# A hybrid encoder step on eight cores: input tiles, norms and the output are moved among the feed forwards' matmuls

**Profile.** How to read it: one execution, slowest core, us unless ns; L and a number is a source line. 1 busy time by engine, 2 the same in 40 slices (tenths; PEclk the granted TensorE clock), 3 DMA queues, 4 the chain that set the end, 5 groups by cost and what they waited for, 6 DMA issues and landing times.

```text
span 2211.5 us, 33082 instructions; the slowest of 8 cores (2200.2 to 2211.5 us)
## 1 busy us (share of the span) xinstructions
PE 1840.7 (83%) x11794; PEld 983.2 (44%) x11941; DVE 801.8 (36%) x1858; ACT 631.3 (29%) x1229; POOL 206.3 (9%) x287
## 2 busy tenths in 40 slices
PE   1569989999987959978897964887899899999954
PEld 1324434555533434665776431333344344554532
DVE  3222231332124978634955322333322221221133
ACT  0221230211023323666677014253211301111033
POOL 5001100010004201100110000000001100100000
PEclk9679989999987979998999976898899999999976
DMA  9416653647033603983667047110385813454012
GB/s 127 131 20 77 89 78 53 134 59 108 2 45 124 89 12 146 197 127 49 83 83 201 1 84 126 19 20 1 37 112 77 123 23 55 62 73 72 1 67 95
DMA packets 214563, 170.43 MB, mean 77 GB/s; under 512 B 29236, under 2 KB 198196, under 8 KB 213876
## 3 DMA queue, kind: packets, MB, share of 16 engines
q0 software_dynamic: 164512, 103.55, 34.8%
q1 hardware_dynamic: 49892, 64.75, 10.3%
HBM read 233.18 MB, written 33.59 MB: 121 GB/s over the span
## 4 chain that ended last, share of the span: by engine, by line
PE 70%; DVE 10%; DMA 8%; ACT 6%; issue 5%; DVEq 0%; ACTq 0%; SPq 0%; another core or an unknown queue 0%; POOLq 0%
PE pp L599 15%; PE pp L571 14%; PE pp L578 14%; PE pp L1703 5%; PE pp L810 3%; PE pp L2519 3%; PE pp L480 2%; ACT sq L457 2%; PE pp L2108 2%; DVE s5xt L1217 2%; DMA xstg<-xp 2%; PE pp L2069 2%; DMA s5small<-ssm_log_dt 2%; PE pp L705 1%; DVE yn L489 1%
## 5 line engine op out<-in xcount | busy, mean ns | idle before, releaser
L571 PE MATMUL pp<-xn,wg 128*128 128x512 bf16 (+1 forms) x1721 | 360.1, 349 | 16.6 <-ACT sg L620 12.1
L578 PE MATMUL pp<-xn,wu 128*128 128x512 bf16 (+1 forms) x1731 | 356.6, 346 | 1.5
L599 PE MATMUL pp<-h,wd 128*128 128x512 bf16 (+1 forms) x1729 | 327.5, 350 | 3.8 <-DVE h L654 1.7
L654 DVE TENSOR_TENSOR h<-pp,sg 128x512 bf16<-128x512 f32 (+1 forms) x220 | 134.3, 611 | 494.8 <-PE pp L578 456.6
L620 ACT ACTIVATE sg<-pp 128x512 bf16<-128x512 f32 (+1 forms) x220 | 117.2, 533 | 509.3 <-PE pp L571 506.4
L571 PEld LDWEIGHTS pp<-xn,wg 128*128 128x128 bf16 x1760 | 160.0, 98 | 184.4 <-issue 20.9
L599 PEld LDWEIGHTS pp<-h,wd 128*128 128x128 bf16 x1760 | 158.6, 99 | 172.0 <-issue 9.2
L578 PEld LDWEIGHTS pp<-xn,wu 128*128 128x128 bf16 x1760 | 159.3, 98 | 166.5 <-issue 0.7
L2168 ACT ACTIVATE P<-pp 128x512 bf16<-128x512 f32 (+1 forms) x352 | 182.7, 584 | 70.7 <-PE pp L2069 30.7
L457 ACT ACTIVATE sq<-hT 128x512 bf16<-128x512 f32 (+1 forms) x200 | 102.5, 556 | 261.8 <-DVE hT L666 174.7
L480 PE MATMUL pp<-sq,onesb 128*128 128x512 bf16 (+2 forms) x202 | 92.2, 480 | 81.0 <-ACT sq L457 77.7
(11 more groups left out here) (299 smaller groups left out, 1939.1 us busy)
## 6 DMA issues: line engine op xcount, KB each, us to landing
wg<-w_ffn_gu POOLq DMA_DIRECT2D x44, 512.0 KB, 6.0
wu<-w_ffn_gu POOLq DMA_DIRECT2D x44, 512.0 KB, 7.9
wd<-w_ffn_d POOLq DMA_DIRECT2D x8, 2816.0 KB, 26.0
hT<-hsc SPq DMA_DIRECT2D x4, 2176.0 KB, 20.4
xstg<-xp SPq DMA_DIRECT2D x16, 512.0 KB, 4.5
ktok<-ck POOLq DMA_DIRECT2D x16, 512.0 KB, 10.2
vtc<-cv POOLq DMA_DIRECT2D x16, 512.0 KB, 7.9
yp<-yst SPq DMA_DIRECT2D x16, 512.0 KB, 2.6
```

What stands on the lines that cost most here:

```text
L571: m = e.matmul(pg[:, 0:w], lhsT=gv[:, kc, j * 128:(j + 1) * 128], rhs=self.fm(self.xn, kc, c0 - s0, c1 - s0, nc_), start=kc == 0, stop=kc ...
L578: m = e.matmul(pu[:, 0:w], lhsT=uv[:, kc, j * 128:(j + 1) * 128], rhs=self.fm(self.xn, kc, c0 - s0, c1 - s0, nc_), start=kc == 0, stop=kc ...
L599: m = e.matmul(pt[:, 0:w], lhsT=wv[:, hc, o * 128:(o + 1) * 128], rhs=self.fm(self.h1, hc, c0 - s0, c1 - s0, nc_), start=hc == 0, stop=hc ...
L654: e.tensor_tensor(out=self.fm(self.h1, hc, c0 - s0, c1 - s0, s1 - s0), in0=self.ps[2 * r + 1][:, 0:w], in1=self.sg[r][:, 0:w], op=ALU.mult ...
```

**Starting point.**

| | us |
|---|---|
| median of 3 runs | 2208.49 (2207.43 to 2211.81) |
| the profiled execution, own time | 2213.06 |
| its span on the slowest core (core 4) | 2211.5 |
| spans of the eight cores | 2200.2 to 2211.5 |
| TensorE busy | 1840.7 (83% of the span) |
| VectorE busy | 801.8 (36%) |
| ScalarE busy | 631.3 (29%) |
| mean granted clock, by core | 0.909 to 0.922 |

**Task.**

```
h = x + 0.5 * SwiGLU_1(rmsnorm(x, g_ffn1))
u, q, k, v = rmsnorm(h, g_mix) @ w_in
h = h + concat(GLU(S5(u)), DiffAttn(q, k, v)) @ w_out
h = h + CrossAttn(rmsnorm(h, g_cross), rmsnorm(mem, g_mem)) @ w_co
x = h + 0.5 * SwiGLU_2(rmsnorm(h, g_ffn2))
y = rmsnorm(x, g_final)
```

**Change tried.**

1. **Start.** SyncE asks for three input tiles first (three buffers instead of two), then loads the gains as rows of a 48 x 128 tile without waits (TensorE turns it once, VectorE copies it), then tiles 3 to 10, lambda, the S5 parameters without waits, then tiles 11 to 16. Tiles 0 to 7 are turned in two pairs of banks; the norm of block 0 stands after tile 5 on TensorE, and in ScalarE's and VectorE's order after tile 3; the norm of block 1 after tile 7. Then the first feed forward starts. Tiles 8 to 16 are turned after the pairs with n = 1, 3, ... 17 of part 0.
2. **S5 parameters.** The log_dt loads now count in d_prm, and TensorE's turn of the parameters, ahead of the first pair, waits for all six. ALiBi rows leave in 11 transfers instead of 21.
3. **Feed forward.** Each half of w_d is loaded once per feed forward (the first half with hp = 5 for f = 1, hp = 1 for f = 2), none for part 1. Downs go block by block, in each block both halves.
4. **Projection 3** goes block by block in banks 4 and 5; the norms of blocks 0 and 1 for the second feed forward are made within it (sums after feature chunk 4 of blocks 1 and 2, scaling chunk by chunk in blocks 2 and 3). POOL asks for the first weights of f = 2 after the last scores of the cross attention.
5. **End.** There is no final stage. After given downs of the last part (n = 0 to 7, 9, 11, ... 21: one tile; n = 23: two) TensorE turns a token tile of hT itself; ScalarE squares both halves in PSUM with a running sum, VectorE adds, ScalarE takes Ln and Exp of one column, VectorE scales by this column and a broadcast g_final into one of three staging tiles, SyncE stores.

The diff, cut to its core:

```diff
     def sync_program(self, e):
+        self.sp_load_x(e, 0, 3)
         self.sp_consts(e)
-        self.sp_load_x(e)
+        self.sp_load_x(e, 3, 11)
         self.sp_attn(e)
         self.sp_s5_small(e)
+        self.sp_load_x(e, 11, 17)
...
     def sp_consts(self, e):
         G = self.G
         for i, nm in enumerate(NORMS):
-            e.dma_start(out=self.gains[:, 8 * i:8 * i + 8], in_=self.W[nm].rearrange("(k p) -> p k", p=128),
-                        allow_slow_non_contiguous=True).then_inc(G["d_gc"].sem, G["d_gc"].up(i))
-            G["d_gc"].wait_ge(e, i)
+            e.dma_start(out=self.grow[8 * i:8 * i + 8, :], in_=self.W[nm].rearrange("(k p) -> k p", p=128)
+                        ).then_inc(G["d_gc"].sem, G["d_gc"].up(i))
+
+    def pe_consts(self, e):
+
+        G = self.G
+        G["const_dve"].wait_ge(e, "idb")
+        G["d_gc"].wait_ge(e, len(NORMS) - 1)
+        e.transpose(self.ps[6][:, 0:48], self.grow[0:48, :], self.idf[0:48, 0:48]).then_inc(G["s_tr"].sem, G["s_tr"].up("gains"))
...
+    def sp_load_x(self, e, i0, i1):
+        G = self.G
+        for i in range(i0, i1):
+            g = G["d_x%d" % (i % 3)]
+            if i >= 3:
+                G["x_tr"].wait_ge(e, (i - 3, 1))
             src = self.xp[i * 128:(i + 1) * 128, :] if i < 16 else self.xs[:, :]
-            e.dma_start(out=self.xstg[i % 2][:, :], in_=src).then_inc(g.sem, g.up(i))
-
-    def pe_load_x(self, e):
-        G = self.G
-        G["const_dve"].wait_ge(e, "idb")
-        for i in range(17):
-            G["d_x%d" % (i % 2)].wait_ge(e, i)
-            for half in range(2):
-                if i >= 1:
-                    G["x_put_act" if half else "x_put_dve"].wait_ge(e, i - 1)
-                for j in range(4):
-                    kc = half * 4 + j
-                    t = e.transpose(self.ps[half][:, j * 128:(j + 1) * 128],
-                                    self.xstg[i % 2][:, kc * 128:(kc + 1) * 128], self.idf[:, :])
-                    if j == 3:
-                        t.then_inc(G["x_tr"].sem, G["x_tr"].up((i, half)))
...
+    def pe_load_x(self, e):
+        G = self.G
+        G["const_dve"].wait_ge(e, "idb")
+        self.pe_x(e, 0)
+        self.pe_consts(e)
+        for i in range(1, 6):
+            self.pe_x(e, i)
+        self.pe_norm(e, ("f", 1, 0), 512)
+        self.pe_x(e, 6)
+        self.pe_x(e, 7)
+        self.pe_norm(e, ("f", 1, 1), 512)
...
+        for b, (c0, c1) in enumerate(TB[:2]):
+            for i in range(4 * b, 4 * b + 4):
+                self.act_x(e, i)
+            G["x_put_dve"].wait_ge(e, 4 * b + 3)
+            G["x_put_act"].wait_ge(e, 4 * b + 3)
+            self.act_norm(e, ("f", 1, b), lambda kc: self.h(kc, c0, c1), c1 - c0)
...
     def dve_load_x(self, e):
         G = self.G
-        for i in range(17):
-            G["x_tr"].wait_ge(e, (i, 0))
-            e.tensor_copy(out=self.x_dst(i, 0), in_=self.ps[0][:, :].rearrange("p (k t) -> p k t", t=128)
-                          ).then_inc(G["x_put_dve"].sem, G["x_put_dve"].up(i))
-
-    def act_load_x(self, e):
-        G = self.G
-        for i in range(17):
-            G["x_tr"].wait_ge(e, (i, 1))
-            e.activation(out=self.x_dst(i, 1), in_=self.ps[1][:, :].rearrange("p (k t) -> p k t", t=128),
-                         func=AF.Copy).then_inc(G["x_put_act"].sem, G["x_put_act"].up(i))
+        for b, (c0, c1) in enumerate(TB[:2]):
+            for i in range(4 * b, 4 * b + 4):
+                self.dve_x(e, i)
+                if i == 0:
+                    self.dve_gains(e)
+            G["x_put_act"].wait_ge(e, 4 * b + 3)
+            G["x_put_dve"].wait_ge(e, 4 * b + 3)
+            self.dve_norm(e, ("f", 1, b), "g_ffn1", lambda kc: self.h(kc, c0, c1),
+                          lambda kc: self.fm(self.xn, kc, c0, c1, SBS[0][1]), c1 - c0)
...
-        return [(half, b, c0, c1, half * 4 + o) for half in range(2) for (b, c0, c1) in self.ffn_blocks(si)
+        return [(half, b, c0, c1, half * 4 + o) for (b, c0, c1) in self.ffn_blocks(si) for half in range(2)
                 for o in range(4)]
+
+    def y_after(self, f, si, n):
+
+        if f == 1 or si == 0 or n >= 8 and n % 2 == 0:
+            return []
+        return [n] if n < 8 else [8 + (n - 9) // 2] if n < 23 else [15, 16]
...
+                if hp == (5 if f == 1 else 1) and si == 0:
+                    if f == 2:
+                        G["p_mm"].wait_ge(e, (3, 7, 4))
                     e.dma_start(out=self.wd[0][:, :].rearrange("p (h n) -> p h n", n=512),
-                                in_=wdv[:, :, 0:512]).then_inc(G["d_wdA"].sem, G["d_wdA"].up((f, si)))
+                                in_=wdv[:, :, 0:512]).then_inc(G["d_wdA"].sem, G["d_wdA"].up(f))
             if si == 1:
-                G["f_down"].wait_ge(e, (f, 0, 1, 1, 7))
-            elif f == 1:
+                continue
+            if f == 1:
                 G["x_tr"].wait_ge(e, (16, 1))
                 G["d_kst"].wait_ge(e, 3)
             e.dma_start(out=self.wd[1][:, :].rearrange("p (h n) -> p h n", n=512),
-                        in_=wdv[:, :, 512:1024]).then_inc(G["d_wdB"].sem, G["d_wdB"].up((f, si)))
+                        in_=wdv[:, :, 512:1024]).then_inc(G["d_wdB"].sem, G["d_wdB"].up(f))
...
+                if f == 1 and si == 0 and self.x_at(n) is not None:
+                    if n == 1:
+                        G["a_lact"].wait_ge(e, 1)
+                    self.pe_x(e, self.x_at(n))
...
+                for i in self.y_after(f, si, n):
+                    self.pe_y(e, i)
...
         for i in range(4):
-            if i:
-                g.wait_ge(e, i - 1)
             e.dma_start(out=dsts[i], in_=srcs[i]).then_inc(g.sem, g.up(i))
-        g = G["d_dt"]
         for gs in range(2):
             src = bass.AP(tensor=W["ssm_log_dt"].tensor, offset=gs, ap=[[0, 64], [2, 16]])
-            if gs:
-                g.wait_ge(e, gs - 1)
             e.dma_start(out=self.S("dt")[64 * gs:64 * gs + 64, :], in_=src, allow_slow_non_contiguous=True
-                        ).then_inc(g.sem, g.up(gs))
+                        ).then_inc(g.sem, g.up(4 + gs))
...
     def pe_s5_params(self, e):
         G = self.G
-        G["d_prm"].wait_ge(e, 3)
-        G["const_dve"].wait_ge(e, "idb")
+        G["d_prm"].wait_ge(e, 5)
+        G["const_dve"].wait_ge(e, "gains")
...
+                m = e.matmul(self.proj_bank(which, n)[:, 0:c1 - c0], lhsT=lhs, rhs=self.proj_src(which, kc, c0, c1), start=kc == 0, stop=kc == KC - 1)
+            m.then_inc(G["p_mm"].sem, G["p_mm"].up((which, oc, bi)))
+            if which == 3 and oc == 4 and bi in (1, 2):
+                self.pe_norm(e, ("f", 2, bi - 1), 512)
+
+    def proj_bank(self, which, n):
+        return self.ps[(4 if which == 3 else 0) + n % 2]
+
+    def proj_tiles(self, which):
+        if which == 3:
+            return [(oc, bi) for bi in range(5) for oc in range(8)]
+        return [(oc, bi) for oc in range(8) for bi in range(5)]
...
+            if which == 3 and bi in (2, 3):
+                self.dve_norm_part(e, ("f", 2, bi - 2), "g_ffn2", oc, self.h(oc, 512 * (bi - 2), 512 * (bi - 1)),
+                                   self.fm(self.xn, oc, 512 * (bi - 2), 512 * (bi - 1), SBS[0][1]))
...
+    def y_bank(self, i, half):
+        return self.ps[2 * (i % 2) + half]
+
+    def y_ready(self, e, i):
+        b = min(i // 4, 4)
+        self.G["f_res"].wait_ge(e, (2, 0 if b < 2 else 1, b, 7))
+
+    def pe_y(self, e, i):
+        G = self.G
+        self.y_ready(e, i)
+        if i >= 2:
+            G["y_put_dve"].wait_ge(e, i - 2)
+        for half in range(2):
+            for j in range(4):
+                t = e.transpose(self.y_bank(i, half)[:, j * 128:(j + 1) * 128], self.h(half * 4 + j, i * 128, (i + 1) * 128), self.idf[:, :])
+        t.then_inc(G["y_tr"].sem, G["y_tr"].up(i))
...
+        for i in range(17):
+            q = self.ysq[i % 2]
+            G["y_tr"].wait_ge(e, i)
+            if i >= 2:
+                G["y_put_dve"].wait_ge(e, i - 2)
+            else:
+                G["f_res"].wait_ge(e, (2, 0, 1, 7))
+            for half in range(2):
+                x = e.activation(out=self.sq[half][:, :], in_=self.y_bank(i, half)[:, :], func=AF.Square, scale=1.0 / 32.0,
+                                 accum_out=q[:, half:half + 1])
+            x.then_inc(G["n_sq"].sem, G["n_sq"].up(("y", i)))
+            G["a_ssq"].wait_ge(e, ("y", i))
+            e.activation(out=q[:, 3:4], in_=q[:, 2:3], func=AF.Ln).then_inc(G["n_ln"].sem, G["n_ln"].up(("y", i)))
+            G["n_ln"].wait_ge(e, ("y", i))
+            e.activation(out=q[:, 3:4], in_=q[:, 3:4], func=AF.Exp, scale=-0.5).then_inc(G["a_rate"].sem, G["a_rate"].up(("y", i)))
+
+    def dve_y(self, e, i):
+        G = self.G
+        q = self.ysq[i % 2]
+        G["n_sq"].wait_ge(e, ("y", i))
+        e.scalar_tensor_tensor(out=q[:, 2:3], in0=q[:, 0:1], scalar=EPS, in1=q[:, 1:2], op0=ALU.add, op1=ALU.add
```

(37 more changed lines are left out.)

230 lines of the change are left out of this document (100 added, 130 removed).

**After the run.** Change in run time: -5.0%.

The changed kernel takes **2100.05 us** (median of 4 runs, 2095.76 to 2101.53) against 2210.15 (2207.43 to 2214.58, with one run more than in the table above): ratio **0.950, 95% interval 0.948 to 0.953**. The forecast was 2095. The profiled execution has an own time of 2098.78 and a span of 2097.2 on core 0, where before it was 2211.5 on core 4. Executions in which the cores of one die took several per cent longer at a lower granted clock are left out of the ratios; experiment 11 keeps one execution of four, and has none.

What follows compares the result with a forecast made beforehand. TensorE bounds the dense stretches, chains of waits the start and end. Gains of 29.5 (start), 11 (projection 3) and 73 (end) sum to 113.5 us, from 2208.5 to 2095 us; range 2068 to 2118.

Steps and rivals of the forecast that it cites:

- The start: Up to the end of the first feed forward's pairs: first gate at 92.5, gain 29.5 us in all.
- The step that chose 43 us: Start: both log_dt loads, issued together, take 43 us, one behind the other, within bounds of 20 and 43.
- the rival I gave 0.12: Start: log_dt's loads overlap, landing in 20 to 25 us, or the norm bounds: 20 less, 2075; chance 0.12.
- Tiles among the pairs: First feed forward: nine tiles turned among the pairs at 1.06 us each give back 9.5 us.
- The Exp of lambda: Second pair of the first feed forward: lambda's Exp with two table loads costs some 0.6 us.
- The weights: First feed forward: w_d's load delays hidden chunk pair 6's weights in POOL's queue, stall 3 us, bounds 0 and 8.
- The cold start: First pairs of the first feed forward: the cold first gate, 3.27 against 1.73 us, is in both kernels.
- The middle: Between start and projection 3: downs by blocks and w_d loaded once change nothing, 0 us either way.
- Projection 3: Projection 3 to the second feed forward: 72 us instead of 83.4, gain 11, bounds 8 and 13.
- The end: Last downs with the final norm's tiles among them: 113 us instead of 185.9, gain 73.
- The rival in which they do: End: the tiles' chains pile up behind the downs, worked off after them, 17 x 2.5 us: about 2125; chance 0.04.
- the rival had a cold group at each return: Turned tiles among dense matmuls: the clock falls at each, 24 x 1.5 = 37 us: 2132; chance 0.06.

Runs made afterwards that it cites:

- experiment 11: Changed kernel with log_dt as a row, w_d late, ssm_d behind tiles, tiles before ALiBi rows, parameters and lambda behind the first pair: 2054.69 us profiled, no ratio.
- experiment 4: Changed kernel with SyncE's wait between the two log_dt loads put back, TensorE still waiting for both: 2097.93 us, ratio 0.948 to the kernel before.
- experiment 6: Changed kernel with the first feed forward's first w_d half requested behind hidden chunk pair 10, not 5: 2091.15 us, ratio 0.9462 to the kernel before.
- experiment 9: Changed kernel with the first feed forward's downs by halves of w_d again, loads unchanged: 2103.15 us, ratio 0.953 to the kernel before.
- experiment 8: Changed kernel with projection 3 in its old order, its norms behind it, gate weights still early: 2108.58 us, ratio 0.956 to the kernel before.
- experiment 1: The changed kernel run again without any edit: 2098.27 us, ratio 0.9505 to the kernel before.
- experiment 2: Changed kernel with log_dt read once as a contiguous row per partition, all waits kept: median 2094.66 us, ratio 0.944 to the kernel before.

**Why the prediction was right, and where it was not.**

**The start.** VectorE's first copy (18.39 for 19 to 20), tile 7 turned (45.8 for 45.9) and log_dt's issue (49.06 for 48.3) came as worked out. The first gate was forecast at 92.5 and came at 89.25. The step that chose 43 us, one load behind the other, was right in that the two overlap hardly at all (experiment 4). It missed that the time of one load is not fixed: alone it takes 11.5 or 19 us by the core, so that two take 20 or 38. In the kernel before every core had the slow rate, and here half of the cores had. So 43 was near for the slowest core (38.2 from the second issue) and wrong for the others, and the number holds only because nearly every execution has a slow core among its eight, which was luck: the rival I gave 0.12 did happen, in one execution of nine by the times, at 2086, though not by an overlap.

**Tiles among the pairs.** 9.5 us forecast, 9 x 0.88 = 7.9 measured. I had taken the busy time, 1.06, for the time on TensorE's path. The Exp of lambda costs 0.80 for the 0.6 forecast.

**The weights.** The stall was in its place, and mis-sized: 3 us forecast with bounds of 0 and 8, 8.4 measured by experiment 6. The gate weights were there 33.2 us after w_d's issue (156.61 to 189.86), at the late end of the 30 to 34 that my numbers gave, and I had taken a value near the early one. That is 6.15 us of wait; the other 2 are matmuls that come back slow, which I had left out.

**The cold start** of the pairs I had called the same before and after. It is not. From the first gate behind log_dt's wait to the next gate it is 6.02 us on core 0, and was 4.83 on core 4 of the kernel before (from 148.91):

```profile
95.27 1.89 PE L631 MATMUL pp<-xn,wg 128*128 128x512 bf16 x8
```

```profile
153.74 1.89 PE L571 MATMUL pp<-xn,wg 128*128 128x512 bf16 x8
```

The start gave 27.9 us instead of 29.5: log_dt is 3.3 better, the tiles 1.6 better, the weights 5.1 worse (8.1 in this trace), the cold pair 1.2 and the Exp 0.2 worse. That these nearly cancel is luck.

**The middle** was forecast at 0. On the two slowest cores 1.5 us more were spent before projection 3 and 0.9 less behind it. But from the first down to projection 3 the eight cores of one execution differ by more than that, 1207.8 to 1214.4 us here and 1210.3 to 1213.0 before, so no loss is shown; experiment 9 shows none by the order of the downs.

**Projection 3**: 72 us forecast, 71.1 measured; gain 11 forecast, 12.3 measured, and 10 by the medians of experiment 8. That the clock might drop at the end of a norm (1.5) did not happen.

**The end**: 113 us forecast, 111.2 measured. Tail behind the sixteenth down 25.4 forecast, 25.6 measured; up to there 87.7 and 85.6, again because a turn costs 0.87 and not 1.06. Chains did not pile up: 4.84 us in a period of 5.62. (The rival in which they do has a slip: 17 x 2.5 us are 42, so it stood for 2137 and not for 2125.)

**The clock** did not fall at the turns: 1.00 from 1986 to 2072, where the rival had a cold group at each return, 37 us. The Trainium skill (TensorE: Matmul & The Clock Gate, section Part 4: PE-mode transpose) says that a transpose in TensorE's transpose mode doesn't count as busy for the clock in the same way as other matmuls. The last downs do not decide on that: there the eight turns of a tile take 0.87 us between groups of 22 dense matmuls, and the clock may have stayed up even if the turns had counted as short gaps, as it stays up over the gaps of 0.5 us in projection 3. So it was wrong of me to call this rival the likeliest by that rule. What bears on the rule is the final stage of the kernel before (core 4, its timeline and windows, beside the earlier trace rows):

```profile
2126.62 5.50 PE L2651 MATMUL pp<-idf,yn 128*128 128x128 f32 x24 [8.48 <-DVE yn L489]
...
2127.00:2130.00 3.00, 2.91 (x15) 2.51 (x14) 0.84 (x2) 0.60 (x1) 0.00 (x0) 0.50 0.00 0
2130.00:2134.00 4.00, 3.10 (x19) 2.25 (x17) 1.23 (x2) 1.20 (x2) 0.00 (x0) 0.82 0.65 264
```

After 8.48 us without a matmul the clock was at 0.50, nothing but turns followed, and it rose to a mean of 0.82: these turns counted as work, so for them the measurement decides and not the page's sentence. They turn fp32 tiles with an identity, and the profile lists them as MATMUL; whether they run in the mode that the page speaks of, no run shows.

**What to carry to other kernels.**

A load that nobody waited for becomes the critical path when its semaphore is merged with one that an early TensorE step waits on: look for who waits, then for the shape of the load. 2048 pieces of 4 bytes cost 20 to 40 us, the same values as 128 rows 3.3 to 5.1. Behind the last dense matmuls, a chain that goes tile by tile among them costs only its turns; a term of time on a queue is read from start to start, not from the busy time.

**What the runs showed of the hardware.**

The time of one element-by-element load differed by a factor of 1.6 to 1.9 between cores of one execution (experiment 4), always for both of a pair of neighbouring cores, and other pairs in other executions (0, 1, 6, 7; then 0 to 3; then 4, 5; then none). The Trainium skill (DMA: Bandwidth & Descriptors, section Measured) says that its figures hold with the pair's other core idle, and that with both cores streaming each gets about half of what the two share. The pairing agrees with that. But these loads move only 8 KB, in experiment 1 no pair was slow though both cores of each load the same (the profile does not say whether at the same time), and no run had one core of a pair load alone. What makes a pair slow stays open.

SyncE is held by such loads: with the two log_dt loads in flight its eight issues of ssm_d took 39.84 us on core 0 and 21.30 on core 4, the longest 9.6 and 4.8 us, though none of them waits for anything. With log_dt as a row (experiment 2, cores 0 and 7) the same eight took 0.43 to 1.36 us each.
